# Square sums of the second layer's queries and keys taken as high and low parts in three groups

## The chip, the cores and the metric

The kernel runs on one core of one Trainium2 chip. The metric is the device time of one execution in microseconds (us), here the median of three runs. Everything is written by hand: each engine has its own instruction stream, and engines meet only at semaphores.

## The reference, cut to what matters

Two layers over 512 tokens of width 1024, in float32. The first is a gated mix of a convolution and an attention, followed by a feed-forward part. The second begins with one wide projection, of which 16 column groups of 128 are queries and keys:

```
h = rms_norm(x, norm_g)
proj = h @ w_in                                  # 512 x 4096
mq, mk, mv, mg, dq, dk, dv, dg = split(proj)     # queries, keys, values, gates of two attentions
mq = rms_norm(mq per head of 64, moba_q_norm)    # and so for mk, dq, dk
rms_norm(x, g) = x * rsqrt(mean(x * x) + 1e-6) * g
```

Each of the 16 groups of 128 columns holds two heads of 64, so 32 mean squares per token are needed before the queries and keys can be used. The change is in how the sums of these squares are formed.

## The kernel before, in words

**Weights.** All weights come as 160 units of 128x1024 float32, in the order of use. SyncE loads unit n into one of four raw buffers (`load`, L363), once the low part of the unit four before it exists. ScalarE copies the raw unit to a rounded type (fp32r) as the high part `w_hi` (`split_weights`, L835); it waits until TensorE has finished unit n-2 (`units_done`), because there are two buffers of each part. GpSimd subtracts, `w_lo = w_raw - w_hi` (`low_weights`, L1771), and signals `lo_ready`. A matmul of nearly full float32 precision is then three fp32r matmuls (`products`, L384 to L386): high by high, high by low, low by high. In both `ahead` helpers the argument runs two units ahead: `ahead(n4, k)` handles unit 4*n4 + k + 2.

**Queries and keys of the second layer.** They are units 120 to 135. `first_four` takes 120 to 123 chunk by chunk, then TensorE does 124, 125, 126 and 127 one by one and 128 to 135 in a loop of two rounds (`four_tiles`, L666). A tile is 8 chunks of 3 matmuls with 512 moving columns, 24 matmuls, into one of the PSUM banks 0 to 3. VectorE drains each tile into `y_qk`, scaled per token. ScalarE squares each drained tile into `sq_q` (`square_q`, L1118), in this order of its stream: high part of unit 126; square 0; high part of unit 127; squares 1 to 5; high part of unit 128; square 6; high part of unit 129; square 7; then a high part and a square in turn. After the 16 tiles TensorE sums the squares over the 64 rows of each head: 16 plain float32 matmuls (L670) with a 128x32 selection matrix of zeros and ones, cut out of `head_sel` so that tile j adds to the rows 2j and 2j+1 of bank 4. The last of them signals `ssq_ready`.

**The rows behind the sums.** VectorE forms mean square plus epsilon (L1256), ScalarE the square root (L1198), VectorE the reciprocal (L1606) and a correction step of three operations, ScalarE the rounded high part of the 32 rows (L1202), VectorE the low part. ScalarE's stream in that place reads: square root (L1198); high part of unit 138; high part of the rows (L1202); loading of an activation table (L1203); high parts of units 139, 140, 141.

**The values.** Behind the sums TensorE takes eight `value_piece` calls, n = 0 to 7, of 12 matmuls each, two to a unit: units 136 to 139. Only after them does it wait for the split rows (`rows_split`).

**GpSimd** in this stretch (L1902) does the low parts of units 124 and 125, fills and masks a 128x512 table of distances (`dist`), and then the low parts of units 126 to 137, one after the other.

The order of all streams is written out by hand; nothing is planned by due times.

Of the kernel before, what the change touches and what calls it, by code (L numbers as in the profile page):

```python
# [7 lines left out]
F32 = mybir.dt.float32  # L8
F32R = mybir.dt.float32r
BF16 = mybir.dt.bfloat16  # L10
ALU = mybir.AluOpType
ACT = mybir.ActivationFunctionType
AX = mybir.AxisListType

P = 128
T = 512
D = 1024
KC = D // P
TB = T // P
CONV = 512  # L20
CC = CONV // P
# [11 lines left out]
U_Q2, U_V2, U_G2, U_W2, UNITS = 120, 136, 144, 152, 160  # L33
# [4 lines left out]
T_GLU, T_V, T_QK, T_G, T_WO, T_UP, T_DN, T_Q2, T_V2, T_G2, T_W2 = 0, 8, 12, 20, 36, 44, 88, 96, 112, 120, 128  # L38
# [40 lines left out]
def two_layer_block(nc, xT, vecs, wstream, outT):  # L79
    with ExitStack() as ctx:  # L80
        at = {}
        top = [-(-nc.sbuf_base // 128) * 128]

        def place(name, shape, dt, offset=None):

            size = int(np.prod(shape[1:])) * (2 if dt == BF16 else 4)
            if offset is None:
                offset = top[0]
                top[0] += -(-size // 128) * 128
            at[name] = offset  # L90
            return nc.alloc_sbuf_tensor_at(name, shape, dt, offset=offset)

        def sem(name):
            return ctx.enter_context(nc.semaphore(name))
# [1 line left out]

        ones = place("ones", [P, P], F32)
        ident = place("ident", [P, P], F32)
        head_sel = place("head_sel", [P, 62], F32)
        ncol = place("ncol", [P, 4, 4], F32)  # L100
        small = place("small", [P, 32], F32)
        smax = place("smax", [P, 2, 4], F32)
# [4 lines left out]
        a_hi = place("a_hi", [P, KC, T], F32R)  # L107
        a_lo = place("a_lo", [P, KC, T], F32R)
        b_hi = place("b_hi", [P, KC, T], F32R)
# [15 lines left out]
        def arena_map(start=arena):  # L125
            pos = [start]

            def put(name, shape, dt):
                size = int(np.prod(shape[1:])) * (2 if dt == BF16 else 4)
                t = place(name, shape, dt, pos[0])  # L130
                pos[0] += -(-size // 128) * 128
                assert pos[0] <= limit, (name, pos[0] - limit)
                return t

            return put
# [60 lines left out]
        y_qk = put("y_qk", [P, 16, T], F32)  # L196
        v2_tok = put("v2_tok", [P, TB, 2 * CONV], F32)
# [23 lines left out]
        sel_t = place("sel_t", [P, 16, P], F32R, at["b_lo"] + 4 * 16 * P)  # L221
        put = arena_map(at["att2"])
        sq_q = put("sq_q", [P, 16, T], F32)
        put = arena_map(at["pt_hi"])
        rows_y = put("rows_y", [32, T], F32)
        rows_t = put("rows_t", [32, T], F32)
# [4 lines left out]
        ps = ctx.enter_context(nc.psum_tensor("ps", [P, 8, 512], F32))  # L231
# [7 lines left out]
        consts = sem("consts")  # L239
        tile_drained, conv_tiles, m1_ready, att_tiles = sem("tile_drained"), sem("conv_tiles"), sem("m1_ready"), sem("att_tiles")  # L240
        split_hi, split_lo = sem("split_hi"), sem("split_lo")
        sq_ready, acc_ready, stat_ready, var_ready, std_ready = (
            sem("sq_ready"), sem("acc_ready"), sem("stat_ready"), sem("var_ready"), sem("std_ready"))
# [9 lines left out]
            sem("taps_done"), sem("mean_ready"), sem("conv_y"), sem("ln_var"), sem("ln_root"))  # L253
        conv_clamped, conv_sig, conv_act = sem("conv_clamped"), sem("conv_sig"), sem("conv_act")
        x_new, sel_ready, dist_ready = sem("x_new"), sem("sel_ready"), sem("dist_ready")
        ssq_ready, rows_var, rows_std, rows_ready = sem("ssq_ready"), sem("rows_var"), sem("rows_std"), sem("rows_ready")
        rows_zeroed, rows_hi_ready, rows_split = sem("rows_zeroed"), sem("rows_hi_ready"), sem("rows_split")
        nb_ready, nb_used = sem("nb_ready"), sem("nb_used")
# [20 lines left out]
        def chunk(buf, j):  # L279

            if isinstance(j, int):
                return buf[:, j, :]
            return buf[:, bass.ds(j, 1), :].rearrange("p a n -> p (a n)")
# [97 lines left out]
        def _(pe):  # L381
            def products(out, s_hi, s_lo, m_hi, m_lo, first=False, last=False):

                pe.matmul(out, s_hi, m_hi, start=first, stop=False, skip_group_check=True)  # L384
                pe.matmul(out, s_hi, m_lo, start=False, stop=False, skip_group_check=True)  # L385
                return pe.matmul(out, s_lo, m_hi, start=False, stop=last, skip_group_check=True)  # L386

            def unit_tile(n, slot, bank, m_hi, m_lo, chunks=KC, at_chunk=0, first=True, last=True, fresh=None, late=None, middle=None):

                pe.wait_ge(lo_ready, n + 1)  # L390
                for c in range(chunks):
                    if fresh is not None:
                        pe.wait_ge(split_lo, fresh + c + 1)
                    if late is not None and c == KC - 1:
                        pe.wait_ge(*late)
                    if middle is not None and c == KC // 2:
                        middle()
                    w = slice(c * P, (c + 1) * P)
                    mm = products(ps[:, bank, :], w_hi[:, slot, w], w_lo[:, slot, w],
                                  m_hi[:, at_chunk + c, :], m_lo[:, at_chunk + c, :],  # L400
                                  first=first and c == 0, last=last and c == chunks - 1)
                mm.then_inc(units_done, 1)

            def four_tiles(i, u0, t0, m_hi, m_lo, fresh=None, late=None):
                for k in range(4):
                    pe.wait_ge(tile_drained, i * 4 + (t0 + k + 1))
                    unit_tile(i * 4 + (u0 + k), k % 2, k, m_hi, m_lo, fresh=fresh if k == 0 else None,
                              late=late if k == 0 else None)
# [60 lines left out]
            for c in range(KC):  # L469
                pe.wait_ge(split_lo, c + 1)  # L470
                if c % 4 == 0:
                    pe.wait_ge(half_lo, c // 4 + 1)
                w = slice(c * P, (c + 1) * P)
                mm = products(ps[:, 0, :], w_hi[:, 0, w], w_lo[:, 0, w], a_hi[:, c, :], a_lo[:, c, :],
                              first=c == 0, last=c == KC - 1)
# [132 lines left out]
            for u in range(4):  # L608
                n = U_AT + u
# [52 lines left out]
            for k in (2, 3):  # L662
                pe.wait_ge(tile_drained, 4 + T_Q2 + k + 1)
                unit_tile(U_Q2 + 4 + k, k % 2, k, a_hi, a_lo)
            with pe.Fori(2, 4) as i:
                four_tiles(i, U_Q2, T_Q2, a_hi, a_lo)  # L666

            for j in range(16):
                pe.wait_ge(sq_ready, 5 * KC + CC + j + 1)
                mm = pe.matmul(ps[0:32, 4, :], head_sel[:, 30 - 2 * j:62 - 2 * j], sq_q[:, j, :],  # L670
                               start=j == 0, stop=j == 15)
            mm.then_inc(ssq_ready, 1)

            def value_piece(u0, n, rows=False, drained=None):

                u, kk = n // 2, n % 2
                if kk == 0:
                    pe.wait_ge(lo_ready, u0 + u + 1)
                w = slice(kk * 512, (kk + 1) * 512)
                for b in range(TB):  # L680
                    tok = slice(b * P, (b + 1) * P)
                    if drained is not None:
                        pe.wait_ge(tile_drained, drained + b + 1)
                    mm = products(ps[:, b, :], a_hi[:, n, tok], a_lo[:, n, tok], w_hi[:, u % 2, w], w_lo[:, u % 2, w],
                                  first=n == 0, last=n == KC - 1)
                    if kk and b == TB - 1:
                        mm.then_inc(units_done, 1)
                    if rows:
                        norm_row(4 * n + b)
# [82 lines left out]
            pe.wait_ge(tile_drained, CREDIT + T_V2)  # L772
            for n in range(KC):
                value_piece(U_V2, n)
            pe.wait_ge(rows_split, 1)
            pe.wait_ge(sel_ready, 1)
            pe.wait_ge(row_copied, 3)
# [49 lines left out]
        def _(act):  # L827
# [9 lines left out]
            def ahead(n4, k, width=UNIT):  # L837

                split_weights(n4 if k < 2 else n4 + 1, (k + 2) % 4, width)
# [275 lines left out]

            def square_q(j, k):
                act.wait_ge(tile_drained, j + (CREDIT + T_Q2 + 1))
                act.activation(chunk(sq_q, j), chunk(y_qk, j), ACT.Square).then_inc(sq_ready, 1)  # L1118


            ahead(U_Q2 // 4 + 1, 0)
# [6 lines left out]
            for k in (2, 3):  # L1128
                ahead(U_Q2 // 4 + 1, k)
                square_q(4 + k, k)  # L1130
            with act.Fori(2, 4) as i:
                for k in range(4):
                    ahead(i + U_Q2 // 4, k)
                    square_q(i * 4 + k, k)
# [633 lines left out]
        def _(pool):  # L1768
# [5 lines left out]
            def ahead(n4, k, width=UNIT):  # L1774
                low_weights(n4 if k < 2 else n4 + 1, (k + 2) % 4, width)
# [4 lines left out]
            pool.memset(mask_bf[:, :], 0.0).then_inc(consts, 1)  # L1780
            pool.memset(tri_f[:, :], -1.0).then_inc(consts, 1)
            pool.memset(neg_ones[:, :].bitcast(F32), -1.0).then_inc(consts, 1)
            pool.memset(head_sel[:, :], 0.0).then_inc(consts, 1)
            pool.wait_ge(consts, 7)
            for m in (ident, ident_bf):
                pool.affine_select(out=m[:, :], in_=m[:, :], compare_op=ALU.not_equal, fill=1.0, base=0,
# [13 lines left out]
            pool.tensor_copy(tri[:, :], tri_f[:, :]).then_inc(consts, 1)  # L1800

            pool.wait_ge(consts, 12)
            pool.memset(head_sel[0:64, 30:31], 1.0).then_inc(consts, 1)
            pool.wait_ge(consts, 13)
            pool.memset(head_sel[64:P, 31:32], 1.0).then_inc(consts, 1)
            pool.wait_ge(consts, 14)

            pool.wait_ge(half_hi, 2)
# [84 lines left out]
            for k in (2, 3):  # L1893
# [5 lines left out]
            pool.wait_ge(dist_ready, 1)  # L1899
            pool.affine_select(out=dist[:, :], in_=dist[:, :], compare_op=ALU.is_ge, fill=NEG, base=T - P,  # L1900
                               pattern=[[-1, T]], channel_multiplier=1).then_inc(dist_ready, 1)
            with pool.Fori(U_Q2 // 4 + 1, U_V2 // 4) as n4:  # L1902
                for k in range(4):
                    ahead(n4, k)

            held = Steps(pool, pool_held)

# [159 lines left out]
```

## Time and profile before

| | us |
|---|---|
| median of 3 runs | 1115.36 (1114.32 to 1118.7) |
| the profiled execution | 1115.53 |
| its span, first to last instruction | 1113.7 |
| TensorE busy | 1068.3 |
| GpSimd busy | 508.7 |
| ScalarE busy | 448.7 |

Times in the trace count from the start of the span. A line such as L670 names the line of the kernel. PE is TensorE, DVE VectorE, ACT ScalarE, POOL GpSimd. Matmul records overlap, so the pace of matmuls is read from start to start, not from their durations. PEclk is the granted TensorE clock as a share of 2.4 GHz; 0.50 is the lower level of 1.2 GHz.

### The profile page before, as it was taken

To read this page: it belongs to the slowest core of one execution; us is meant where nothing else is said; L and a number is where in the kernel's file an instruction comes from. 1 tells how busy PE (TensorE), PEld (TensorE's weight loads), DVE (VectorE), ACT (ScalarE), POOL (GpSimd) and SP (SyncE) were. 2 spreads that over 40 slices of the span, in tenths; PEclk is the share of its full clock that TensorE was granted. 3 is DMA by queue.
4 is the path that set the end of the run, shared out by engine and by line. 5 is a ranking of instruction groups with operands and counts; after the bars stand their busy time and mean duration, and the time that the engine had idled before them with its cause. 6 is when DMAs were issued, how large, how long until landed. Compare 5 with 4: busy or idle time off the path is not lost.

```text
span 1113.7 us, 13320 instructions
## 1 busy us (share of the span) xinstructions
PE 1068.3 (96%) x4850; PEld 872.6 (78%) x4850; DVE 542.6 (49%) x863; ACT 448.7 (40%) x646; POOL 508.7 (46%) x302
## 2 busy tenths in 40 slices
PE   6999999999999899999999999989999989989878
PEld 4888887888888678888888888878885777777767
DVE  5799764563352744434343210036212358898621
ACT  5322346787552433323232322233321235666521
POOL 3344465843344234444444464452441535657442
PEclk9999999999999999999999999999999999899989
DMA  6222221111242212232222232331221211101021
GB/s 215 95 95 95 95 76 40 56 57 58 75 170 94 76 60 91 97 103 101 95 94 94 95 114 95 113 129 40 77 94 57 75 58 38 39 20 39 19 85 48
DMA packets 25964, 91.02 MB, mean 82 GB/s; under 512 B 3008, under 2 KB 3136, under 8 KB 25792
## 3 DMA queue, kind: packets, MB, share of 16 engines
q1 hardware_dynamic: 25920, 90.42, 24.1%
q8 instruction: 29, 0.48, 0.2%
q14 instruction: 15, 0.12, 0.0%
HBM read 88.31 MB, written 2.10 MB: 81 GB/s over the span
## 4 chain that ended last, share of the span: by engine, by line
PE 88%; DVE 6%; issue 2%; ACT 1%; POOL 1%; DMA 0%; SPq 0%; DVEq 0%; ACTq 0%; POOLq 0%
PE ps L384 28%; PE ps L386 27%; PE ps L385 27%; DVE s L1255 1%; PE ps L670 1%; PE ps L514 1%; PE ps L725 1%; PE ps L508 1%; PE ps L421 1%; DVE att L1718 1%; DVE pt_lo L1263 1%; DMA resid<-x_t 0%; DVE s L1647 0%; PE ps L450 0%; DVE s L1670 0%
## 5 line engine op out<-in xcount | busy, mean ns | idle before, releaser
L1771 POOL TENSOR_TENSOR w_lo<-w_raw,w_hi 128x1024 fp32r<-128x1024 f32 x155 | 369.5, 2384 | 515.2 <-ACT w_hi L835 469.1
L835 ACT ACTIVATE w_hi<-w_raw 128x1024 fp32r<-128x1024 f32 (+1 forms) x151 | 158.0, 1047 | 359.8 <-PE ps L386 359.3
L384 PE MATMUL ps<-a_hi,w_hi 128*128 128x512 f32 x496 | 200.6, 404 | 16.6 <-DVE w_lo L1263 7.3
L385 PE MATMUL ps<-a_lo,w_hi 128*128 128x512 f32 x496 | 196.3, 396 | 0.0
L386 PE MATMUL ps<-a_hi,w_lo 128*128 128x512 f32 x496 | 196.3, 396 | 0.0
L384 PE MATMUL ps<-b_hi,w_hi 128*128 128x512 f32 x432 | 170.7, 395 | 11.7 <-issue 8.3
L385 PE MATMUL ps<-b_lo,w_hi 128*128 128x512 f32 x432 | 170.1, 394 | 0.0
L386 PE MATMUL ps<-b_hi,w_lo 128*128 128x512 f32 x432 | 170.1, 394 | 0.0
L384 PEld LDWEIGHTS ps<-a_hi,w_hi 128*128 128x128 f32 x496 | 95.2, 192 | 39.1 <-issue 10.4
L386 PEld LDWEIGHTS ps<-a_hi,w_lo 128*128 128x128 f32 x496 | 95.0, 191 | 20.7
L385 PEld LDWEIGHTS ps<-a_lo,w_hi 128*128 128x128 f32 x496 | 95.3, 192 | 19.0 <-issue 0.2
L384 PEld LDWEIGHTS ps<-b_hi,w_hi 128*128 128x128 f32 x432 | 82.1, 190 | 30.6 <-issue 9.4
L386 PEld LDWEIGHTS ps<-b_hi,w_lo 128*128 128x128 f32 x432 | 82.2, 190 | 17.4
L385 PEld LDWEIGHTS ps<-b_lo,w_hi 128*128 128x128 f32 x432 | 82.1, 190 | 17.0
L1344 DVE SCALAR_TENSOR_TENSOR ps<-u_pad,vec,ps 128x512 f32<-128x512 f32 x112 | 75.5, 749 | 0.0
L384 PE MATMUL ps<-h_hi,w_hi 128*128 128x512 f32 x176 | 68.5, 389 | 0.0
L385 PE MATMUL ps<-h_lo,w_hi 128*128 128x512 f32 x176 | 68.5, 389 | 0.0
L386 PE MATMUL ps<-h_hi,w_lo 128*128 128x512 f32 x176 | 68.5, 389 | 0.0
L1259 DVE TENSOR_TENSOR up_h<-up_u,up_s 128x512 f32<-128x512 f32 x22 | 49.3, 2242 | 21.7 <-ACT up_s L1083 21.6
L1259 DVE TENSOR_TENSOR sq_f<-sq_f 128x512 f32<-128x512 f32 x14 | 10.3, 735 | 96.3 <-ACT sq_f L1108 95.7
L1259 DVE TENSOR_TENSOR up_u<-ps,scale_row 128x512 f32<-128x512 f32 x22 | 15.2, 690 | 84.5 <-PE ps L386 84.5
L1157 ACT ACTIVATE s<-s,neg_max 128x512 f32<-128x512 f32 (+1 forms) x64 | 35.1, 550 | 11.7 <-DVE neg_max L1255 11.5
(288 smaller groups left out, 1698.3 us busy)
## 6 DMA issues: line engine op xcount, KB each, us to landing
w_raw<-weights SPq DMA_DIRECT2D x159, 512.0 KB, 3.3
resid<-x_t SPq DMA_DIRECT2D x8, 256.0 KB, 5.7
resid<-x_t SPq DMA_DIRECT2D x1, 2048.0 KB, 9.4
out_t<-out_sb SPq DMA_DIRECT2D x8, 256.0 KB, 2.0
w_raw<-weights SPq DMA_DIRECT2D x2, 256.0 KB, 4.7
vec<-vecs SPq DMA_DIRECT2D x1, 220.0 KB, 9.0
vec<-vecs SPq DMA_DIRECT2D x1, 4.0 KB, 1.6
```

What stands on the lines that cost most here:

```text
L384: pe.matmul(out, s_hi, m_hi, start=first, stop=False, skip_group_check=True)
L385: pe.matmul(out, s_hi, m_lo, start=False, stop=False, skip_group_check=True)
L386: return pe.matmul(out, s_lo, m_hi, start=False, stop=last, skip_group_check=True)
L421: pe.matmul(ps[:, 5, :], tri[:, :], src, start=True, stop=True, skip_group_check=True)
L508: pe.matmul(z[:, w], tri[:, :], parts[:, w], start=False, stop=False, skip_group_check=True)
L514: mm = pe.matmul(z[:, o:o + width], neg_ones[:, :], parts[:, Z_COL[j2]:Z_COL[j2] + width], start=False, stop=False, skip_group_check=True)
L670: mm = pe.matmul(ps[0:32, 4, :], head_sel[:, 30 - 2 * j:62 - 2 * j], sq_q[:, j, :], start=j == 0, stop=j == 15)
L835: act.activation(w_hi[:, k % 2, 0:width], w_raw[:, k, 0:width], ACT.Copy).then_inc(hi_ready, 1)
L1157: e = act.activation(s2[:, head, w], s2[:, head, w], ACT.Exp, bias=neg_max[:, head, b:b + 1], accum_out=den[:, head, b:b + 1])
L1259: return dve.tensor_tensor(out, in0, in1, op)
L1344: V.do(dve.scalar_tensor_tensor(out=acc if k == TAPS - 1 else part, in0=src, scalar=w, in1=part, op0=ALU.mult, op1=ALU.add))
L1771: pool.tensor_tensor(w_lo[:, k % 2, 0:width], w_raw[:, k, 0:width], w_hi[:, k % 2, 0:width].bitcast(F32), ALU.subtract).then_inc(lo_ready, 1)
```

## The change

The square sums become 32 fp32r matmuls: for each tile one with the rounded square (`sq_hi`) and one with what the rounding left (`sq_lo`). ScalarE writes each square twice, rounded and in float32; GpSimd forms the difference in place. The selection matrix is now 128x128. TensorE takes tiles 0 to 7 between the two rounds of `four_tiles`, tiles 8 to 12 before the values, and tiles 13 to 15 behind the second `value_piece`. On GpSimd the differences 0, 1 and 2 stand in front of the low part of unit 126, and one more difference stands behind each low part from there on.

```diff
-        head_sel = place("head_sel", [P, 62], F32)
+        head_sel = place("head_sel", [P, 158], F32R)
...
+        sq_lo = place("sq_lo", [P, 16, T], F32R, at["sq_q"])
+        sq_hi = (place("sq_hi0", [P, KC, T], F32R, at["v2_tok"]), place("sq_hi1", [P, KC, T], F32R, at["b_hi"]))
...
# TensorE
-            with pe.Fori(2, 4) as i:
-                four_tiles(i, U_Q2, T_Q2, a_hi, a_lo)
-
-            for j in range(16):
-                pe.wait_ge(sq_ready, 5 * KC + CC + j + 1)
-                mm = pe.matmul(ps[0:32, 4, :], head_sel[:, 30 - 2 * j:62 - 2 * j], sq_q[:, j, :],
-                               start=j == 0, stop=j == 15)
-            mm.then_inc(ssq_ready, 1)
+            def square_sums(first, last):
+
+                for j in range(first, last):
+                    pe.wait_ge(sq2_lo, j + 1)
+                    sel = head_sel[:, 30 - 2 * j:158 - 2 * j]
+                    pe.matmul(ps[:, 4, :], sel, sq_hi[j // KC][:, j % KC, :], start=j == 0, stop=False, skip_group_check=True)
+                    mm = pe.matmul(ps[:, 4, :], sel, sq_lo[:, j, :], start=False, stop=j == 15, skip_group_check=True)
+                if last == 16:
+                    mm.then_inc(ssq_ready, 1)
+
+            four_tiles(2, U_Q2, T_Q2, a_hi, a_lo)
+            square_sums(0, 8)
+            four_tiles(3, U_Q2, T_Q2, a_hi, a_lo)
+            square_sums(8, 13)
...
             for n in range(KC):
                 value_piece(U_V2, n)
+                if n == 1:
+                    square_sums(13, 16)
# ScalarE
             def square_q(j, k):
                 act.wait_ge(tile_drained, j + (CREDIT + T_Q2 + 1))
-                act.activation(chunk(sq_q, j), chunk(y_qk, j), ACT.Square).then_inc(sq_ready, 1)
+                act.activation(sq_hi[j // KC][:, j % KC, :], y_qk[:, j, :], ACT.Square)
+                act.activation(sq_q[:, j, :], y_qk[:, j, :], ACT.Square).then_inc(sq2_hi, 1)
...
-            with act.Fori(2, 4) as i:
+            for i in range(2, 4):
# GpSimd
-            pool.memset(head_sel[:, :], 0.0).then_inc(consts, 1)
+            pool.memset(head_sel[:, :].bitcast(F32), 0.0).then_inc(consts, 1)
...
-            with pool.Fori(U_Q2 // 4 + 1, U_V2 // 4) as n4:
+            def square_low(j):
+                pool.wait_ge(sq2_hi, j + 1)
+                pool.tensor_tensor(sq_lo[:, j, :], sq_q[:, j, :], sq_hi[j // KC][:, j % KC, :].bitcast(F32), ALU.subtract
+                                   ).then_inc(sq2_lo, 1)
+
+            for u in range(3):
+                square_low(u)
+            for n4 in range(U_Q2 // 4 + 1, U_V2 // 4):
                 for k in range(4):
                     ahead(n4, k)
+                    square_low(4 * (n4 - U_Q2 // 4 - 1) + k + 3)
+            square_low(15)
```

## Rows read from the trace of the kernel before

**Rows 1.** The page: the chain that ended last, shares of the span by engine.

```profile
PE 88%; DVE 6%; issue 2%; ACT 1%; POOL 1%; DMA 0%; SPq 0%; DVEq 0%; ACTq 0%; POOLq 0%
```

**Rows 2.** Windows: stretch and length; busy (instructions) per engine; granted clock; DMA share, GB/s.

```profile
842.40:856.40 14.00, 14.00 (x34) 3.51 (x33) 0.69 (x1) 1.58 (x2) 2.38 (x2) 1.00 0.17 65
856.40:878.40 22.00, 21.98 (x96) 17.87 (x96) 6.77 (x6) 5.64 (x6) 7.19 (x3) 1.00 0.16 56
```

**Rows 3.** Tile `sq_q`: minimum, median and maximum ns of the summing matmuls.

```profile
L670 PE MATMUL ps<-sq_q,head_sel x32: 592/592/617, 842.5 to 855.8; 128*32 128x512 f32 x32
```

**Rows 4.** Timeline (start us, length us, engine, line, operation) around the sums.

```profile
842.16 0.39 PE L386 MATMUL ps<-a_hi,w_lo 128*128 128x512 f32 x1
...
842.48 13.92 PE L670 MATMUL ps<-sq_q,head_sel 128*32 128x512 f32 x32
...
842.70 0.69 DVE L1259 TENSOR_TENSOR y_qk<-ps,scale_row 128x512 f32 x1 [4.75 <-PE ps L386]
...
856.66 0.40 PE L385 MATMUL ps<-w_lo,a_hi 128*128 128x512 f32 x1
```

**Rows 5.** Timeline from the high part of unit 126 to the squares.

```profile
783.22 1.05 ACT L835 ACTIVATE w_hi<-w_raw 128x1024 fp32r<-128x1024 f32 x1
...
784.36 2.40 POOL L1771 TENSOR_TENSOR w_lo<-w_raw,w_hi 128x1024 fp32r<-128x1024 f32 x1 [5.72 <-ACT w_hi L835]
...
787.98 0.39 PE L384 MATMUL ps<-a_hi,w_hi 128*128 128x512 f32 x1
...
788.24 1.06 ACT L835 ACTIVATE w_hi<-w_raw 128x1024 fp32r<-128x1024 f32 x1 [3.45 <-PE ps L386]
...
789.21 2.69 ACT L1118 ACTIVATE sq_q<-y_qk 128x512 f32<-128x512 f32 x5
```

**Rows 6.** Groups of GpSimd by shape: count, busy us, mean ns, idle before.

```profile
L1771 POOL TENSOR_TENSOR w_lo<-w_raw,w_hi 128x1024 fp32r<-128x1024 f32 x147 | 354.7, 2414 | 497.9 <-ACT w_hi L835 451.8 <-ACT w_hi L854 45.6
...
L1914 POOL TENSOR_TENSOR q_lo<-y_qk,q_hi 128x512 fp32r<-128x512 f32 x8 | 10.4, 1297 | 0.0
```

**Rows 7.** Timeline of TensorE at its first wait for a weight's low part.

```profile
17.43 0.51 PE L384 MATMUL ps<-a_hi,w_hi 128*128 128x512 f32 x1 [2.29 <-POOL w_lo L1771]
17.78 0.40 PE L385 MATMUL ps<-a_lo,w_hi 128*128 128x512 f32 x1
...
18.82 0.63 PE L385 MATMUL ps<-a_lo,w_hi 128*128 128x512 f32 x1
19.25 0.63 PE L386 MATMUL ps<-a_hi,w_lo 128*128 128x512 f32 x1
```

**Rows 8.** Windows at waits of TensorE and behind them.

```profile
952.40:954.20 1.80, 0.00 (x0) 0.00 (x0) 1.80 (x3) 1.29 (x3) 1.30 (x2) 0.75 0.47 116
954.20:960.10 5.90, 5.89 (x23) 5.60 (x24) 3.53 (x7) 1.15 (x2) 1.99 (x3) 0.50 0.13 53
994.00:995.60 1.60, 0.03 (x1) 0.00 (x0) 1.60 (x4) 1.15 (x2) 0.76 (x3) 1.00 0.06 23
...
1026.00:1027.90 1.90, 0.06 (x2) 0.04 (x1) 1.89 (x3) 1.34 (x3) 1.35 (x2) 1.00 0.47 99
1028.40:1031.60 3.20, 3.20 (x14) 2.96 (x13) 3.02 (x6) 0.29 (x1) 0.66 (x1) 0.50 0.11 45
1056.10:1060.90 4.80, 0.00 (x0) 0.01 (x1) 3.44 (x2) 3.96 (x5) 2.36 (x1) 0.81 0.00 0
1060.90:1065.70 4.80, 4.78 (x11) 3.79 (x12) 2.60 (x4) 0.63 (x1) 1.95 (x2) 0.50 0.31 109
```

**Rows 9.** Timeline of the work behind the sums, up to unit 139.

```profile
856.43 0.69 DVE L1256 TENSOR_SCALAR ps<-ps 32x512 f32<-32x512 f32 x1 [13.04 <-PE ps L670]
...
863.92 1.28 ACT L1203 ACT_TABLE_LOAD   x1
...
868.73 2.40 POOL L1771 TENSOR_TENSOR w_lo<-w_raw,w_hi 128x1024 fp32r<-128x1024 f32 x1 [3.04 <-ACT w_hi L835]
...
872.78 0.39 PE L384 MATMUL ps<-w_hi,a_hi 128*128 128x512 f32 x1
```

More of the change, by code:

```diff
@@ L255, in two_layer_block @@
         x_new, sel_ready, dist_ready = sem("x_new"), sem("sel_ready"), sem("dist_ready")
+        sq2_hi, sq2_lo = sem("sq2_hi"), sem("sq2_lo")
         ssq_ready, rows_var, rows_std, rows_ready = sem("ssq_ready"), sem("rows_var"), sem("rows_std"), sem("rows_ready")
@@ L1802, in _ @@
             pool.wait_ge(consts, 12)
-            pool.memset(head_sel[0:64, 30:31], 1.0).then_inc(consts, 1)
+            pool.memset(head_sel[0:64, 30:31].bitcast(F32), 1.0).then_inc(consts, 1)
             pool.wait_ge(consts, 13)
-            pool.memset(head_sel[64:P, 31:32], 1.0).then_inc(consts, 1)
+            pool.memset(head_sel[64:P, 31:32].bitcast(F32), 1.0).then_inc(consts, 1)
             pool.wait_ge(consts, 14)
```

## The prediction

> **What bounds the kernel now.** I read the page first: its chain of work that ended last is TensorE for 88% [rows 1]. Then the windows around the change. From 842.4 to 878.4 us TensorE has no gap, at a full granted clock [rows 2], so here every microsecond of TensorE work counts in full and nothing else does, as long as weights arrive in time. The tile view shows what is to be replaced: the 16 float32 sums are 32 records of some 592 ns, from 842.5 to 855.8 us [rows 3]. Last I looked along the timeline for what TensorE would wait for if GpSimd and ScalarE get more to do: the high part of unit 127, the squares behind it, and the low part of unit 126 [rows 5]; and the chain of rows behind the sums [rows 9].
>
> **Step 1, the sums themselves: -6.8.** The last matmul of the tiles starts at 842.16, the second of the values at 856.66 [rows 4]: 14.50 us for one ordinary matmul, the 32 float32 records and one more ordinary one. The ordinary step comes from the values: the second of them starts at 856.66 and the 73rd at 872.78 [rows 4, 9], 71 steps, 0.227 us each. The same stretch with 32 fp32r matmuls is 34 x 0.227 = 7.72 us. The saving is 14.50 - 7.72 = 6.78 us. I take the new matmuls at the ordinary step because shape, type and width are those of the ordinary ones (128x128 weights, 512 columns, fp32r). Upper bound of the saving: the 13.92 us of the block [rows 4] less 32 steps and with it no transition at all, 6.66 to 6.78; lower bound: if each of the three groups costs a restart of 0.12 us (below), 6.4.
>
> The Trainium skill ("FP8 and Floating Point Precision", TensorE Precision Notes) says that true float32 takes four passes through the array. By that, 16 sums would have been 64 passes of 0.227 us, 14.5 us, against 7.25 us for the new 32, an estimate of 7.3 us saved. The trace has 13.92 us for the 64, so each is a little shorter than an ordinary step; I keep the rows' 6.8. By the page the forecast would be 0.5 us lower.
>
> **Step 2, the three differences in front of unit 126's low part: +7.5.** This is where I expect the gain to go. Before, GpSimd forms the low part of unit 126 at 784.36, straight behind ScalarE's high part of 783.22, and TensorE begins that unit at 787.98 [rows 5]. In the change GpSimd must first do differences 0, 1 and 2. Difference 2 needs square 2, and in ScalarE's stream squares 1 and 2 stand behind the high part of unit 127. That one waits until TensorE has finished unit 125: it runs at 788.24, after TensorE would already like to start unit 126 [rows 5]. So:
> - squares: five took 2.69 us [rows 5], a step of 0.52 us and the last one 0.61. Now each is two. Square 1 is ready at 789.21 + 1.04 + 0.09 = 790.34, square 2 at 791.38.
> - differences: 128x512 on GpSimd takes 1.30 us, 128x1024 takes 2.41 [rows 6]; I use 1.28 for one that follows another directly. Difference 1: 790.42 to 791.70; difference 2 to 792.96.
> - low part of unit 126: 792.96 + 2.40 = 795.35.
> - TensorE starts unit 126 at about 795.4 instead of 787.98: 7.4 us idle. A restart costs 0.12 us more: 17.78 - 17.43 = 0.35 against 0.227 [rows 7].
>
> Nothing covers this: TensorE's next work in order is unit 126, and all behind it queues (the square sums included). Behind GpSimd's waiting instruction stand the low parts of 126 and 127; SyncE's reload of that raw buffer waits for the first of these too, but the buffer is needed two units later. Bounds: 6.9 if the differences take as little as half a 1024 one (1.2) and the squares overlap a little more, 8.0 if one of the operations is held up. After this the scheme is in balance: a unit takes TensorE 24 x 0.227 = 5.45 us, GpSimd needs 2.40 + 1.28 = 3.7 and ScalarE 1.06 + 1.04 = 2.1 of it, and a low part ends about 3.8 us after the unit two before it has ended, so 1.6 us early. No further stall until the values; differences 0 to 7, 8 to 12 and 13 to 15 are all there when TensorE comes to them (the latest, 15, about 6.3 us after the end of unit 135, is wanted 7.7 us after it).
>
> **Step 3, the clock behind that stall: +2.2.** After an idle stretch of 4.8 us the clock was at 0.50 for the next 4.8 us of matmuls; after one of 1.8 us it was at 0.50 for 5.9 us in one place, after 1.9 us for 3.2 us in another; after 1.6 us it stayed at 1.00 [rows 8]. At the lower level a matmul starts every 0.43 us instead of 0.227 [rows 7], so a stretch at it loses a little under half its length: 1.5, 2.2 and 2.8 us for the three. I take the 4.8 us one, whose idle stretch is nearest to mine. Bounds 1.4 and 3.2.
>
> **Step 4, the sums end later, behind two value pieces: +2.0.** Let T be the start of the values. Before, VectorE's first step behind the sums (856.43) to the end of the table load (863.92 + 1.28 = 865.20) takes 8.77 us [rows 9], and the low part of unit 139 is there at 871.13, 1.65 us before TensorE wants it at 872.78 [rows 9]. Now the last summing matmul is the 30th from T, starts at T + 6.58, and VectorE follows 0.54 us after the start (842.16 to 842.70 [rows 4]): T + 7.12. The chain is unchanged in kind, so the table load ends at T + 15.9; the high part of unit 139 stands behind it in ScalarE's stream, to T + 17.0; its low part to T + 19.5. TensorE is there after 78 matmuls, at T + 17.7. Stall 1.8, restart 0.12. Unit 138 is close to late but in time: its high part stands only behind the square root and its low part ends at about T + 11.9, wanted at T + 12.2. Bounds of this stall: 1.4 and 2.5. It is just as long as the idle stretches of rows 8 behind which the clock fell both times, so I add one shorter stretch at the lower level, 3.2 us long: **+1.6** (0 to 2.8).
>
> **Step 5, costed at nothing.** ScalarE's second square (16 x 0.52 us) and GpSimd's differences from the fourth on lie beside the tiles. The wider selection matrix is filled at the start, while TensorE waits for the first weights. Loops written out instead of run as loops: the stretches that are written out already, as the values, run without gaps [rows 2]. Behind the values nothing is brought forward by other engines: the drains and all later work follow TensorE.
>
> **Sum.** -6.8 + 7.5 + 2.2 + 2.0 + 1.6 = +6.5 us on the profiled 1115.53, that is 1122.0; the median of the runs is 0.2 lower, so 1121.8.
>
> **Rivals.**
> - *Small loss, no change that can be measured.* The two stalls as above, but a short stretch at the lower clock behind the first (1.4) and none behind the second: -6.8 + 7.5 + 1.4 + 2.0 = +4.1, 1119.5. For it: after 1.6 us of waiting the clock stayed [rows 8]. Against: it takes the lower end of one cost and zero for the other. Chance 0.36, with what lies up to 1120.9.
> - *Faster, 1110.6.* If the low part of unit 126 were not held up, only the sums' saving and the second stall would be left: -6.8 + 2.0 = -4.8. The mechanism is that square 2 gets ready before unit 125 is finished, and it decides from 787.98 - 2.40 - 2 x 1.28 = 783.0 for square 1 on [rows 5, 6]. For it: the drained tiles lie there early enough, only the order of ScalarE's stream stands against it. Against: that order, and the wait for unit 125. Chance 0.05.
> - *Larger loss, 1125.2.* The clock stays low for 5.9 us behind both stalls: +2.8 +2.8, and one of the attention's own short waits further on meets the lower clock once more, +1.5: -6.8 + 7.5 + 2.8 + 2.0 + 2.8 + 1.5 = +9.8, 1125.2. Chance 0.09.
> - *The forecast*, +5.6 to +9: chance 0.50.
>
> **How the numbers follow.** A measurement of this kernel tells about 0.5% from no change, here 5.6 us, so faster is below 1109.8 and slower above 1120.9. My forecast lies only 0.9 us above that bound. Slower: 0.50 + 0.09 = 0.59. The faster rival ends at -4.8 with the second stall and at -6.8 without, so only part of it passes the bound: 0.03 faster. The rest, 0.38, is no measurable change. The range takes the lower ends of steps 2 to 4 with no second fall of the clock (-6.8 + 6.9 + 1.4 + 1.5 = +3.0, and 1.0 for later stretches meeting the clock differently: 1117.4) to the upper ones (-6.8 + 8.1 + 3.0 + 2.3 + 2.8 = +9.4: 1124.8).
>
> **What would show it.** Step 1: the summing matmuls at 0.227 us from start to start, 7.3 us in all. Step 2: TensorE idle 7.4 us at 788, released by GpSimd's low weight part; GpSimd's three 128x512 subtractions in front of it, the second starting behind 790. Step 3: a granted clock of 0.50 for 3 to 6 us behind it. Step 4: a second wait of 1.8 us about 17.7 us into the values, again on a low weight part, with the table load just before the high part. I am wrong if TensorE's wait before unit 126 is well under 7 us, if the second wait is absent (unit 139's high part not behind the table load), or if the sums do not run at the ordinary step.

## The result and the profile after

The changed kernel takes 1121.68 us (median of 5 runs, 1120.82 to 1121.93) against 1115.36 before: the ratio is 1.005 with a 95% interval of 1.0033 to 1.0066. Run again beside other kernels it took 1120.77 us against 1116.15, again 1.005 (1.0035 to 1.0064). The forecast was 1121.8. That the change costs time is clear of the measurement; how it adds up is below, and one term of the forecast's sum, +1.6 us, did not show.

The page of the changed kernel, span, TensorE and the chain by engine, to be read beside [rows 1]:

```profile
span 1119.1 us, 13295 instructions
...
PE 1062.7 (95%) x4850; PEld 875.5 (78%) x4850; DVE 542.0 (48%) x863; ACT 456.5 (41%) x662; POOL 530.1 (47%) x318
...
PE 87%; DVE 7%; issue 2%; ACT 2%; POOL 1%; DMA 0%; SPq 0%; DVEq 0%; ACTq 0%; POOLq 0%
```

TensorE is 5.6 us less busy and the span is 5.4 us longer. The view of what TensorE waited for (total us, times, longest) names the line; of its three waits one of 1.25 us lies at the start of the kernel, at 16.84 us, and the other two, 7.21 and 1.47 us, are the ones below:

```profile
PE ps L387 <- POOL w_lo L1783: 9.9, 3, 7.2
```

Start and attention vary from one execution to the next, so I compare one stretch, from the small matmuls ahead of unit 125 to the first matmul of the second half of the values (behind units 136 to 139). Windows of it, the kernel before first and the changed one below it (length; busy of PE, PEld, DVE, ACT, POOL; clock; DMA share; GB/s):

```profile
781.60:879.30 97.70, 96.78 (x401) 71.65 (x400) 18.34 (x24) 28.04 (x36) 35.96 (x16) 1.00 0.24 81
```

```profile
779.50:881.90 102.40, 92.83 (x401) 75.65 (x399) 18.31 (x24) 36.17 (x52) 55.85 (x32) 0.97 0.23 77
```

From the starts of those two matmuls (781.64 and 879.31; 779.50 and 881.94) the stretch is 97.67 us before and 102.44 after: +4.8. The 16 extra squares are the 8.1 us that ScalarE is busier, the 16 differences GpSimd's 19.9. TensorE lost time to them in two places only.

The first wait, in the timeline of the changed kernel (start, length, engine, line). It answers to [rows 5]:

```profile
783.25 1.30 POOL L1916 TENSOR_TENSOR sq_lo<-sq_q,sq_hi 128x512 fp32r<-128x512 f32 x1 [6.75 <-ACT sq_q L1130]
...
786.10 1.06 ACT L846 ACTIVATE w_hi<-w_raw 128x1024 fp32r<-128x1024 f32 x1 [2.93 <-PE ps L389]
...
788.27 2.49 POOL L1916 TENSOR_TENSOR sq_lo<-sq_q,sq_hi 128x512 fp32r<-128x512 f32 x2 [3.72 <-ACT sq_q L1130]
...
788.62 0.61 ACT L1130 ACTIVATE sq_q<-y_qk 128x512 f32<-128x512 f32 x1
...
790.72 2.35 POOL L1783 TENSOR_TENSOR w_lo<-w_raw,w_hi 128x1024 fp32r<-128x1024 f32 x1
...
793.22 0.76 PE L387 MATMUL ps<-a_hi,w_hi 128*128 128x512 f32 x1 [7.21 <-POOL w_lo L1783]
793.78 0.63 PE L388 MATMUL ps<-a_lo,w_hi 128*128 128x512 f32 x1
```

Read it from the bottom: TensorE starts unit 126 at 793.22, released by the low part that began at 790.72; in front of that stand differences 1 and 2 (788.27); these began when square 1 was done; and the squares stand behind the high part of unit 127 (786.10), which waited for TensorE to finish unit 125. Then the matmuls go at 0.43 us. Windows of that piece, and of the second wait and what follows it:

```profile
793.20:797.70 4.50, 4.48 (x11) 3.53 (x12) 0.00 (x0) 0.00 (x0) 4.50 (x3) 0.50 0.36 117
873.70:875.20 1.50, 0.10 (x1) 0.00 (x0) 0.00 (x0) 1.06 (x1) 1.50 (x2) 1.00 0.00 0
875.20:879.00 3.80, 3.73 (x16) 3.11 (x17) 0.00 (x0) 0.00 (x0) 2.36 (x2) 1.00 0.50 157
```

The clock is at its lower level behind the first wait and at the full one behind the second. The sums and the second wait in the timeline (the sums answer to [rows 4], the rest to [rows 9]):

```profile
828.05 0.39 PE L673 MATMUL ps<-sq_hi,head_sel 128*128 128x512 f32 x1
...
831.53 0.39 PE L674 MATMUL ps<-sq_lo,head_sel 128*128 128x512 f32 x1
...
862.49 0.39 PE L674 MATMUL ps<-sq_lo,head_sel 128*128 128x512 f32 x1
...
862.92 0.69 DVE L1268 TENSOR_SCALAR ps<-ps 32x512 f32<-32x512 f32 x1 [8.34 <-PE ps L674]
...
870.40 1.28 ACT L1215 ACT_TABLE_LOAD   x1
...
871.70 1.06 ACT L846 ACTIVATE w_hi<-w_raw 128x1024 fp32r<-128x1024 f32 x1
...
872.84 4.72 POOL L1783 TENSOR_TENSOR w_lo<-w_raw,w_hi 128x1024 fp32r<-128x1024 f32 x2 [5.19 <-ACT w_hi L846]
...
873.41 0.39 PE L389 MATMUL ps<-w_hi,a_lo 128*128 128x512 f32 x1
875.26 0.50 PE L387 MATMUL ps<-w_hi,a_hi 128*128 128x512 f32 x1 [1.47 <-POOL w_lo L1783]
```

The sums go at (831.53 - 828.05) / 15 = 0.232 us. The high part of unit 139 follows the table load without a gap, and its low part is what TensorE waits for.

### The profile page after: what moved, and what is told of

The parts are those of the page before. It is cut to its first block, busy times and chain, and to the rows that moved or that the text cites. A ratio compares the mean times of both kernels' runs of the same rounds, so it can differ in the third digit from the quotient of the medians.

```text
span 1119.1 us, 13295 instructions
## 1 busy us (share of the span) xinstructions
PE 1062.7 (95%) x4850; PEld 875.5 (78%) x4850; DVE 542.0 (48%) x863; ACT 456.5 (41%) x662; POOL 530.1 (47%) x318
## 4 chain that ended last, share of the span: by engine, by line
PE 87%; DVE 7%; issue 2%; ACT 2%; POOL 1%; DMA 0%; SPq 0%; DVEq 0%; ACTq 0%; POOLq 0%
PE ps L387 27%; PE ps L389 26%; PE ps L388 26%; PE ps L734 1%; PE ps L517 1%; DVE s L1267 1%; DVE s L1682 1%; PE ps L511 1%; POOL w_lo L1783 1%; PE ps L424 1%; DVE s L1659 1%; DVE att L1730 1%; DVE pt_lo L1275 1%; PE ps L453 0%; ACT w_hi L846 0%
## 5 line engine op out<-in xcount | busy, mean ns | idle before, releaser
L1271 DVE TENSOR_TENSOR y_qk<-ps,scale_row 128x512 f32 (+1 forms) x16 | 10.7, 689 | 67.8 <-PE ps L389 62.7
```

The costliest lines, as they stand in the source:

```text
L1271: return dve.tensor_tensor(out, in0, in1, op)
```

## The experiments

"Theory A" in the expectations is this: the sums alone gain 6.6 to 6.8 us, and two waits for a low weight part, each put there by an order of instructions, with the clock behind the first, take more than that. Its rivals carry letters there; the main ones are that the doubled work of ScalarE and GpSimd costs by its amount (B), or that the loss lies further on (C). "Stretch" is the one above; each median stands beside runs of the kernel before on the same chip.

| kernel | stretch us | median us | before, same chip | ratio (95%) |
|---|---|---|---|---|
| before | 97.7 | | | |
| the change | 102.4 | 1121.68 | 1115.36 | 1.0050 (1.0033 to 1.0066) |
| again | 102.9 | 1120.77 | 1116.15 | 1.0050 (1.0035 to 1.0064) |
| weight first | 92.9 | 1111.28 | 1116.34 | 0.9950 (0.9931 to 0.9968) |
| unit 139 first | 100.9 | 1117.88 | 1116.34 | 1.0014 (1.0001 to 1.0027) |
| squares first | 99.3 | 1115.95 | 1116.34 | 0.9994 (0.9977 to 1.0011) |
| sums together | 100.8 | 1117.59 | 1116.34 | 1.0015 (0.9997 to 1.0034) |
| both orders | 91.1 | 1109.19 | 1116.15 | 0.9949 (0.9931 to 0.9968) |
| wait filled | 100.5 | 1117.82 | 1116.15 | 1.0018 (1.0006 to 1.0031) |
| three only | 106.5 | 1125.49 | 1116.15 | 1.0075 (1.0052 to 1.0098) |
| weight first, sums together | 91.1 | 1108.73 | 1115.69 | 0.9928 (0.9914 to 0.9943) |
| high sums only | 87.3 | 1103.44 | 1115.69 | 0.9892 (0.9874 to 0.9910) |

**The low part of unit 126 first.**

```diff
-            for u in range(3):
-                square_low(u)
+            behind = {0: (0,), 1: (1, 2), 2: (3, 4), 3: (5, 6)}
             for n4 in range(U_Q2 // 4 + 1, U_V2 // 4):
                 for k in range(4):
                     ahead(n4, k)
-                    square_low(4 * (n4 - U_Q2 // 4 - 1) + k + 3)
+                    m = 4 * (n4 - U_Q2 // 4 - 1) + k
+                    for j in behind.get(m, (m + 3,)):
+                        square_low(j)
```

> The changed kernel with one edit on GpSimd: the low part of unit 126 stands in front of difference 0, and differences 1 to 6 follow in pairs behind the next three low parts. Theory A (the loss sits in the wait of TensorE before unit 126, 7.4 us, and 2.2 us of matmuls at the lower clock behind it): the wait is gone, 1121.7 - 9.5 = 1112.2. Rival B (the 16 differences and 16 more squares load GpSimd and ScalarE, and weights come late all along): little changes, 1119 to 1122. Rival C (the loss lies behind the values, in the attention): 1112 too in this stretch, but the kernel ends as far above it as it gained.

The median is 1111.28, 5.1 us under the kernel before beside it, and the stretch 9.6 us shorter than in the change, against 9.5 expected. The same 16 differences and 32 squares are done (GpSimd 55.99 us busy), so rival B falls; that the median moved as far disposes of rival C. Its stretch in windows, and its timeline, with GpSimd's low part of unit 126 in front of the first difference and only the second wait left:

```profile
781.70:874.60 92.90, 90.50 (x402) 74.25 (x400) 18.37 (x24) 36.14 (x52) 55.99 (x32) 1.00 0.26 85
```

```profile
784.42 2.41 POOL L1783 TENSOR_TENSOR w_lo<-w_raw,w_hi 128x1024 fp32r<-128x1024 f32 x1 [5.72 <-ACT w_hi L846]
...
786.79 1.29 POOL L1916 TENSOR_TENSOR sq_lo<-sq_q,sq_hi 128x512 fp32r<-128x512 f32 x1
...
867.90 0.50 PE L387 MATMUL ps<-w_hi,a_hi 128*128 128x512 f32 x1 [1.47 <-POOL w_lo L1783]
```

**The high part of unit 139 first.**

```diff
             split_unit(U_V2 + 2)
+            split_unit(U_V2 + 3)
             act.wait_ge(rows_ready, 1)
...
-            for n in (3, 4, 5):
+            for n in (4, 5):
```

> The changed kernel with one edit on ScalarE: the high part of unit 139 stands in front of the high part of the rows and the table load. Theory A: TensorE's second wait (1.5 us idle, 1.7 from start to start) is gone and nothing else moves, 1120.0. Rival B (that low part is late because GpSimd is busy): the wait stays, 1121.7.

The second wait is gone and the stretch is 1.6 us shorter, as expected, so GpSimd was not too busy for that low part (rival B here). The high part now runs before the rows and the table load, in the timeline:

```profile
869.54 1.06 ACT L846 ACTIVATE w_hi<-w_raw 128x1024 fp32r<-128x1024 f32 x1 [3.28 <-PE ps L389]
...
870.68 2.40 POOL L1784 TENSOR_TENSOR w_lo<-w_raw,w_hi 128x1024 fp32r<-128x1024 f32 x1 [1.94 <-ACT w_hi L846]
870.88 0.59 ACT L1215 ACTIVATE rows_hi<-ps 32x512 fp32r<-32x512 f32 x1 [0.28 <-DVE ps L1625]
871.49 1.28 ACT L1216 ACT_TABLE_LOAD   x1
```

The median went further than the stretch, to 1117.88 where 1120.0 was expected, by ratio some 4 us under the change instead of 1.7.

**Squares 1 and 2 first.**

```diff
             square_q(0, 0)
+            square_q(1, 1)
+            square_q(2, 2)
             ahead(U_Q2 // 4 + 1, 1)
-            for k in (1, 2, 3):
-                square_q(k, k)
+            square_q(3, 3)
```

> The changed kernel with one edit on ScalarE: squares 1 and 2 stand in front of the high part of unit 127; GpSimd's order is left. Theory A prices the first wait as square 2, then two differences of 1.28 and 2.4 for the low part: with the squares ready at 784.2 and 785.3 the low part ends at 789.4 instead of 793.0, so the wait falls from 7.4 to 3.6 us and the time to 1118.0, the clock still falling behind it. Rival D (the wait is GpSimd's three differences alone, 3.9 us, whatever ScalarE does): the wait keeps its length, 1121.7.

TensorE's idle stretch is 3.48 us long where it was 7.21, from start to start 3.65 us lost where it was 7.38 (3.6 expected), with GpSimd's order unchanged; rival D is out. The low part begins at 785.80, right behind three differences in a row; behind the wait the clock is low again, as the timeline and the windows show:

```profile
782.07 3.77 POOL L1917 TENSOR_TENSOR sq_lo<-sq_q,sq_hi 128x512 fp32r<-128x512 f32 x3 [6.75 <-ACT sq_q L1130]
...
785.80 2.35 POOL L1784 TENSOR_TENSOR w_lo<-w_raw,w_hi 128x1024 fp32r<-128x1024 f32 x1
...
788.30 0.77 PE L387 MATMUL ps<-a_hi,w_hi 128*128 128x512 f32 x1 [3.48 <-POOL w_lo L1784]
```

```profile
788.30:793.00 4.70, 4.70 (x11) 3.73 (x12) 0.00 (x0) 0.79 (x2) 4.65 (x3) 0.50 0.34 119
```

The stretch is 3.2 us shorter (3.7 expected): the matmuls behind the shorter wait stayed slow for longer, until 793.97, which is 5.67 us for 13 steps, 2.7 us lost where the change lost 2.2. The median, 1115.95, came out 2 us lower than the 1118.0 expected.

**All sums in one group.**

```diff
             four_tiles(2, U_Q2, T_Q2, a_hi, a_lo)
-            square_sums(0, 8)
             four_tiles(3, U_Q2, T_Q2, a_hi, a_lo)
-            square_sums(8, 13)
+            square_sums(0, 16)
...
-                if n == 1:
-                    square_sums(13, 16)
```

> The changed kernel with all 32 summing matmuls in one group where they stood before, between the last tile and the values. Theory A: the rows are formed beside the values as before, the second wait is gone, and TensorE does not wait for difference 15 (ready 6.4 us after the last tile, wanted after 30 x 0.23 = 6.9), so 1121.7 - 1.7 = 1120.0. Rival E (the three groups are needed): TensorE waits for the last differences some microseconds, 1122 to 1124.

The stretch is 1.7 us shorter, there is no wait for difference 15 and none for unit 139. The median, 1117.59, is 2.4 us under the 1120.0 expected. Difference 15 ends 0.7 us before TensorE takes it, in the timeline (its start; the last two sums):

```profile
854.80 1.29 POOL L1913 TENSOR_TENSOR sq_lo<-sq_q,sq_hi 128x512 fp32r<-128x512 f32 x1
...
856.77 0.40 PE L673 MATMUL ps<-sq_hi,head_sel 128*128 128x512 f32 x1
857.01 0.39 PE L674 MATMUL ps<-sq_lo,head_sel 128*128 128x512 f32 x1
```

So the three groups bring nothing that one does not, and the last of them makes the second wait. Rival E is out.

**The change once more.** No edit.

> The changed kernel itself once more, beside the next three on one chip: in the profile the stretch from unit 125 to the second half of the values was 4.8 us longer than before, while the median was 6.3 us higher. If the rest is only the changing start and attention, it comes out between 4 and 6 us above the kernel before; if the second wait draws the lower clock in most executions, which it did not in the profiled one, it stays at 6 or more.

It stands 4.6 us above by the medians and 5.6 by the ratio; the second wait is 1.47 us again and the clock behind it stays at 1.00 in this profile too. Both figures lie in the 4 to 6 us of the first expectation, but the interval of the ratio (3.9 to 7.1 us) does not exclude the second. The stretch is 102.9 and not 102.4 us because the matmuls behind the first wait stayed slow until 799.03: 5.52 us for 13 steps, 2.6 us lost.

**Both orders changed.** The edits of the first two experiments in one kernel.

> Both edits of order together: the low part of unit 126 first on GpSimd, the high part of unit 139 before the rows on ScalarE. Theory A: the two waits are independent, so the stretch from unit 125 to the second half of the values is 9.6 + 1.6 = 11.2 us shorter than in the changed kernel, 6.4 shorter than before, the sums' saving alone; about 6.4 us under the kernel before. Rival C (what is saved there is given back in the attention): same as the kernel before.

The stretch is 91.1 us: 11.3 us shorter than in the change and 6.6 shorter than before, the saving of the sums and nothing else, at a clock of 1.00 throughout. The median is 1109.19, 7.0 us under the kernel before, so nothing of it is given back in the attention (rival C). Windows:

```profile
779.60:870.70 91.10, 90.21 (x401) 74.30 (x399) 18.32 (x24) 36.08 (x52) 56.03 (x32) 1.00 0.26 87
```

**The first wait filled.**

```diff
+            pe.wait_ge(tile_drained, CREDIT + T_Q2 + 4)
+            extra(31, a_hi[:, 0, :])
             for k in (2, 3):
                 pe.wait_ge(tile_drained, 4 + T_Q2 + k + 1)
                 unit_tile(U_Q2 + 4 + k, k % 2, k, a_hi, a_lo)
```

> The changed kernel with 31 matmuls of no use (a bank that is free) in front of unit 126, 7.0 us of TensorE work inside the wait of 7.4. Theory A: the wait for the low part stays, the clock does not fall, and the 2.0 us of matmuls at the lower clock are saved: stretch 2.0 us shorter than in the changed kernel, about 1119.7. Rival F (the matmuls behind the wait are slow for another reason, as GpSimd's subtractions running beside them): no change.

The wait for the low part is still there (the idle rest is 0.30 us), GpSimd still subtracts beside the matmuls behind it, and these now run at the full clock: 24 matmuls in 5.4 us. The stretch is 1.9 us shorter though unit 126 begins 0.1 us later in it (794.97 - 781.13 = 13.84 us from its start against 13.72), so the clock behind the first wait costs 1.9 to 2.1 us by itself; rival F is out. The median, 1117.82, is 1.9 us under the 1119.7 expected. Timeline and windows:

```profile
787.48 7.19 PE L424 MATMUL ps<-a_hi,tri 128*128 128x512 f32 x31
...
792.43 2.39 POOL L1785 TENSOR_TENSOR w_lo<-w_raw,w_hi 128x1024 fp32r<-128x1024 f32 x1
...
794.97 0.47 PE L387 MATMUL ps<-a_hi,w_hi 128*128 128x512 f32 x1 [0.30 <-POOL w_lo L1785]
```

```profile
794.90:800.30 5.40, 5.33 (x24) 4.44 (x25) 0.00 (x0) 0.00 (x0) 4.76 (x3) 1.00 0.41 124
```

**The three subtractions alone, in the kernel before.**

```diff
+            for j in range(3):
+                pool.wait_ge(sq_ready, 5 * KC + CC + j + 1)
+                pool.tensor_tensor(v2_tok[:, j, 0:T], sq_q[:, j, :], sq_q[:, j, :], ALU.subtract)
             with pool.Fori(U_Q2 // 4 + 1, U_V2 // 4) as n4:
```

> The kernel before with one part of the change alone: three 128x512 subtractions on GpSimd in front of the low part of unit 126, each waiting for its square 0, 1, 2 (written to space not in use); the float32 sums and the single squares stay. Theory A: square 2 is ready at 790.3, two subtractions and the low part end at 794.8, TensorE waits 6.9 us and loses 2.1 to the clock: 9.0 above the kernel before, 1124.4. Rival B (it is the doubled work of both engines that costs): no more than 4 us above.

The stretch is 8.9 us longer than before (9.0 expected) and the median 9.3: three instructions of 1.04 us each in the wrong place cost the kernel nine, so rival B is out here too. Two small misses cancel in the 9.0: the wait is 6.4 us from start to start and not 6.9, because a subtraction took 1.04 us and not 1.28, and the lower clock behind it took 2.5 and not 2.1. The timeline:

```profile
788.29 2.04 POOL L1904 TENSOR_TENSOR v_tok<-sq_q 128x512 f32<-128x512 f32 x2 [3.98 <-ACT sq_q L1118]
790.28 4.66 POOL L1771 TENSOR_TENSOR w_lo<-w_raw,w_hi 128x1024 fp32r<-128x1024 f32 x2
...
792.76 0.77 PE L384 MATMUL ps<-a_hi,w_hi 128*128 128x512 f32 x1 [6.23 <-POOL w_lo L1771]
```

**Weight first, and the sums together.** The edits of the first and the fourth experiment.

> The changed kernel with the low part of unit 126 first on GpSimd and all 32 summing matmuls in one group between the last tile and the values; ScalarE's order is left. Theory A: the three groups serve nothing that one group does not, once the weights come in time: as the kernel with both edits of order, stretch 6.5 us shorter than before, 1109 to 1110. Rival E (TensorE waits for difference 15): 2 us or more above that.

The stretch is 91.1 us as with both orders, the median 1108.73. The ScalarE order need not be touched if the sums stay in one group. Both orders and this kernel are faster than the change and than the kernel before, than the latter by 0.5 and 0.7%; their intervals overlap.

**Only the sums of the high parts.** The kernel with both orders, and:

```diff
-                    pe.matmul(ps[:, 4, :], sel, sq_hi[j // KC][:, j % KC, :], start=j == 0, stop=False, skip_group_check=True)
-                    mm = pe.matmul(ps[:, 4, :], sel, sq_lo[:, j, :], start=False, stop=j == 15, skip_group_check=True)
+                    mm = pe.matmul(ps[:, 4, :], sel, sq_hi[j // KC][:, j % KC, :], start=j == 0, stop=j == 15, skip_group_check=True)
```

> The kernel with both edits of order, and only the 16 sums of the high parts; the sums of the low parts are left out (GpSimd still forms them and TensorE still waits for them), so the mean squares are those of the rounded squares. Theory A: with no wait left, 16 matmuls are worth 16 x 0.23 = 3.7 us, the stretch 10.3 us shorter than before, about 1105.5. Rival G (this place is bound by the differences or the rows now, not by TensorE): less than 1 us below the kernel with both edits.

This kernel leaves out the low parts' sums. The stretch is 3.8 us shorter than with both orders, 3.7 expected, and the median, 1103.44, 2 us lower than the 1105.5 expected. TensorE bounds this place with no slack once the waits are gone; rival G is out. Windows:

```profile
781.10:868.40 87.30, 86.38 (x385) 71.20 (x384) 18.34 (x24) 36.10 (x52) 56.01 (x32) 1.00 0.27 90
```

## Why the prediction was right, point by point

**Step 1, the sums (-6.8).** Right in kind, a little off in size: the new matmuls take 0.232 us from start to start, not 0.227, and with both waits removed the stretch is 6.6 us shorter than before. The estimate by the page "FP8 and Floating Point Precision" (TensorE Precision Notes) of the Trainium skill, 7.3, is further off than the one by the rows. One float32 sum took 13.92 / 16 = 0.87 us, 3.8 ordinary steps, so the trace agrees with the four passes of that page to about 4%.

**Step 2, the first wait (+7.5).** The path went as written: square 2 behind the high part of unit 127, two differences, then the low part. From start to start the loss is 7.4 us: unit 126 begins 793.22 - 779.50 = 13.72 us after the small matmuls and not 787.98 - 781.64 = 6.34. Weight first, squares first and three only confirm it from three sides.

**Step 3, the clock (+2.2).** In the timeline it lasts from 793.22 until the full pace is back at 797.88: 4.66 us for 11 steps, 2.2 us lost. The filled wait gives 1.9 to 2.1 for it alone, and the second profile of the change 2.6.

**Step 4, the second wait (+2.0).** Found at unit 139 behind the table load; from start to start it loses 875.26 - 873.41 - 0.23 = 1.6 us, and the step behind it 0.1 more (0.34 us). Unit 139 first, and the sums together, each took 1.6 to 1.7 off the stretch.

**The clock behind the second wait (+1.6).** This term failed. In both profiles of the change, and in weight first, squares first and wait filled, which have the same wait, the clock stayed at 1.00 behind an idle stretch of 1.47 us. One slip is plain: I compared a start-to-start loss of 1.8 us with the idle stretches of [rows 8]. As the profile counts idle time, the 1.8 is 1.8 - (0.39 - 0.227) = 1.64 us, and the three of [rows 8] are, in the timeline of the kernel before:

```profile
954.21 0.79 PE L384 MATMUL ps<-pt_hi,v_hi 128*128 128x512 f32 x1 [1.84 <-DVE pt_lo L1263]
995.64 1.31 PE L725 MATMUL ps<-ident,s 128*128 128x128 f32 x10 [1.61 <-DVE s L1670]
1027.86 0.50 PE L384 MATMUL ps<-pt_hi,v_hi 128*128 128x512 f32 x1 [1.84 <-DVE pt_lo L1263]
```

So mine belonged with the stretch after which the clock had stayed. But the length alone does not decide, and this the prediction had not allowed for. In the twelve profiles the clock stayed at 1.00 for the next 3 us behind each of 13 idle stretches of 1.40 to 1.61 us, and fell behind 24 of 26 stretches of 1.83 or 1.84 us; yet behind one of 2.82 us, which all the kernels have 36.8 us after the end of the stretch compared here, it was low in the profile of the kernel before and stayed at 1.00 in both profiles of the change. Timeline and window of the kernel before, then of the changed one:

```profile
916.10 0.79 PE L384 MATMUL ps<-a_hi,w_hi 128*128 128x512 f32 x1 [2.82 <-DVE v_tok L1255]
916.10:919.10 3.00, 3.00 (x7) 2.42 (x8) 2.96 (x5) 0.65 (x1) 3.00 (x4) 0.50 0.01 3
```

```profile
918.71 0.50 PE L387 MATMUL ps<-a_hi,w_hi 128*128 128x512 f32 x1 [2.82 <-DVE v_tok L1267]
918.70:921.70 3.00, 2.99 (x13) 2.21 (x13) 2.96 (x5) 0.67 (x1) 3.00 (x4) 1.00 0.00 0
```

What decides it in such a place is not shown.

**The sum.** Without that term the steps of the forecast give +4.9 us. What they measured, -6.6 + 7.4 + 2.2 + 1.7, is +4.7, and the stretch shows +4.8. The medians show +4.6 and +6.3, the ratios 0.5%, some 5.6 us. So the steps 1 to 4 were right, and that the median came within 0.2 us of 1121.8 is partly luck: it was met with a term of 1.6 us that no profile shows. The rival of a small loss had this point right, no fall of the clock behind the second wait; its 1.4 us for the clock behind the first was too low. Two upper bounds in the sum of the range (3.0 and 2.3) are also smaller than in the steps (3.2, and 2.5 without the restart); nothing measured comes near them.

**What stays open.** Outside the stretch the profiled executions differ with no edit to explain it: from the start of the span to the stretch 778.3 to 782.1 us, and from the 2.82 us wait to the first output tile 157.8 us before, 160.7 and 157.8 in the two profiles of the change, 162.4 with the weight first. That scatter is of the size of what is left over. But five medians, against the runs of the kernel before beside them, lie lower than their stretches say: the wait filled by 1.2 us, unit 139 first by 1.6, sums together by 1.8, high sums only by 1.9, squares first by 2.0; weight first, both orders, weight first with sums together, and three only agree within 0.5 us. A clock that falls behind the second wait in some executions of the change would explain unit 139 first and sums together, but not the other three, and none of the five profiles with that wait shows it.

## What to carry to other kernels

In a stream that forms weights just in time, a small instruction costs what it waits for and not what it takes: three subtractions of 1.04 us ahead of one weight cost nine, 6.4 of them the wait and 2.5 the lower clock behind it. Before putting work in front of such an instruction, follow its input back to the engine that is being fed; here it led over the square and the high part of unit 127 to unit 125. In weight first the same differences, and longer ones of 1.3 us, cost nothing one place further back, behind the weight. And a stage fed by sums that are made late should be checked for what stands behind it in the other queues, here the high part of a weight behind a table load.

## What the runs showed of the hardware that was not expected

- Useless matmuls in a wait kept the clock at 1.00: 31 of them, 7.0 us of TensorE work, delayed the weight's first matmul by 0.1 us and made the stretch 1.9 us shorter.
- The price of the clock did not grow with the length of the wait. Behind idle stretches of TensorE of 3.48, 6.23 and 7.21 us the matmuls went at 0.43 us from start to start for 5.7, 5.2 and 4.7 to 5.5 us, which lost 2.7, 2.5 and 2.2 to 2.6 us; behind 1.47 us it was nothing, in five profiles of five.
- Behind the same idle stretch of 2.82 us, in the same place, the granted clock was 0.50 in the profile before and 1.00 in both profiles of the change.
- The summing matmuls, of the same shape and type as the others, took 0.232 us from start to start where the ordinary ones take 0.227; the first five ordinary steps behind the first group, from 831.77 to 832.93, also took 0.232.
